# Scattering an expert's result one stretch earlier: behind the first gate/up unit instead of behind the last

## The chip, the cores and the metric

The kernel runs on one core of a Trainium2 chip. Its time is the device time of one execution in microseconds (us). The core has a matrix engine (TensorE), a vector engine (VectorE), an engine for functions (ScalarE), a general engine (GpSimd) and SyncE, which in this kernel issues all transfers from the chip's memory (DMA). In the profile they are PE, DVE, ACT, POOL and SP; PEld is TensorE's loading of weights, which can run beside its products. Each engine works through its own list of instructions in order, and engines meet only at semaphores.

## The reference

One layer of a decoder on 256 tokens of width 1024, all in float32: a gated mix of a short convolution and block attention, then a layer of 32 experts of which each token uses 4. Only the experts bear on this change:

```
hn = rmsnorm(h);  logits = hn @ router_w + router_b
top_val, top_idx = top_k(logits, 4);  top_w = softmax(top_val)
# for each expert e, over the tokens that chose it:
gu   = xb @ w_gate_up[e] + b_gate_up[e]          # 1024 -> 2048
gate = minimum(gu[:, :1024], 7);  up = clip(gu[:, 1024:], -7, 7)
act  = (up + 1) * (gate * sigmoid(1.702 * gate))
y    = act @ w_down[e] + b_down[e]               # 1024 -> 1024
h[tokens] += top_w * y
out = rmsnorm_final(h)
```

## The kernel before

The span has two parts. Up to about 313 us the mixers run: 44 units of weights, each split into a high and a low part. Then come the 32 experts, one after the other, each over up to 64 token slots. An expert's weights arrive as six transfers of 2 MB, four for gate and up and two for down, into a ring of ten buffers. SyncE issues the transfer into a buffer as soon as TensorE has counted the unit that used it before (`unit_used`).

The order of TensorE's work is written out by hand in `body` (from L710 on). For an expert `e` it is:

- the bias products of gate and up (L725);
- gate/up units 0 to 3 (L731), 16 products each; between units 1 and 2 it gathers the tokens of expert `e + 1` (L678), between units 2 and 3 it transposes them (L690);
- behind unit 3 the scatter of the expert before, `e - 1` (L696 and L698, in the helper `scatter`): eight products that add `y_hi` and `y_lo`, the two parts of that expert's weighted result, through the matrix `scat_sb` onto the tokens' rows in four banks of accumulators. Ahead of it stand the waits of `scatter_waits` (L806). Expert 0 has no expert before it and starts the four banks with the down bias instead (`start_result`, L668);
- the transposes of the activated values (L769), which wait for `act_ready`, then of the slot matrix (L775), and one-column products for the slot weights (L777);
- the two down units (L784).

VectorE and ScalarE work beside it. Gate goes through VectorE L1240, ScalarE's sigmoid L956 and VectorE L1243; up, once unit 3 is done, through VectorE L1245; L1249 multiplies the two and signals `act_ready`. After the down units ScalarE writes `y_hi` (L967, L969) and VectorE `y_lo` (L1256), half by half. ScalarE writes `scat_sb` at L964. The scatter of expert 31 stands in `finish`, behind everything.

Of the kernel before, what the change touches and what calls it, by code (L numbers as in the profile page):

```python
# [46 lines left out]
TT = SEQ // P  # L47
# [70 lines left out]
def build(nc, x, table, norm_mix_g, w_in, conv_w, w_conv_out, w_attn_out, w_out, norm_ffn_g, router_w,  # L118
          router_b, w_gate_up, b_gate_up, w_down, b_down, norm_final_g, out):
    with ExitStack() as ctx:  # L120
# [73 lines left out]
        def tb(name, lo=0, n=None):  # L194
            a, b = TABLE[name]
            return tab[:, a + lo:(b if n is None else a + lo + n)]
# [138 lines left out]
        def buffer_of(it, u):  # L335
            return buffers[BUFFER_ORDER[place(it, u)[0]]]

        def wait_expert_unit(eng, it, u):

            at, loads = place(it, u)  # L340
            eng.wait_ge(buffer_in[at], loads * 16)
# [164 lines left out]
        def _(pe):  # L506
# [150 lines left out]
            def flip_weights():  # L657
                pe.wait_ge(weighted, 1)
                for t in range(TT):
                    mm = pe.transpose(ps[0:EXPERTS, XG, t * P:(t + 1) * P], weight[:, t, :], tb("ident"))  # L660
                mm.then_inc(routed, 1)
# [9 lines left out]
            def gather(g, done):  # L671

                pe.wait_ge(onehot_ready, g)
                if not (isinstance(done, int) and done == 0):
                    pe.wait_ge(y_lo_ready, done * 2)
                for t in range(TT):
                    for n in range(2):
                        mm = pe.matmul(ps[n * SLOTS:(n + 1) * SLOTS, XG, :], onehot[:, t, :],  # L678
                                       n_tok[:, t, n * HALF:(n + 1) * HALF], start=(t == 0), stop=(t == TT - 1),
                                       skip_group_check=True)  # L680
                mm.then_inc(gathered, 1)

            def flip_gathered(g):
                if isinstance(g, int) and g == 1:
                    keep_busy(BUSY_STEP)
                pe.wait_ge(xg_ready, g)
                for c in range(2):
                    for r in range(2):
                        k = 2 * c + r
                        mm = pe.transpose(ps[:, XG_T, k * P:(k + 1) * P],  # L690
                                          xg_sb[:, 2 * c * P:2 * (c + 1) * P].rearrange("q (p r) -> q r p", r=2)[:, r, :],
                                          tb("ident"))
                mm.then_inc(xg_flipped, 1)

            def scatter(t, n, restart=False):
                pe.matmul(ps[:, 4 + 2 * t + n, :], scat_sb[:, t, :], y_hi[:, n, :],  # L696
                          start=restart, stop=False, skip_group_check=True)
                return pe.matmul(ps[:, 4 + 2 * t + n, :], scat_sb[:, t, :], y_lo[:, n, :],  # L698
                                 start=False, stop=True, skip_group_check=True)
# [10 lines left out]
            def body(r, e):  # L710
                it = r * EXPERTS + e
                g = r * (EXPERTS + 1) + e + 1
                first_expert = isinstance(it, int) and it == 0

                pe.wait_ge(bias_in, 16 * 4)
                pe.wait_ge(pick_ready, g)
                if not first_expert:
                    pe.wait_ge(scat_ready, it)
                if not isinstance(it, int):
                    pe.matmul(ps[:, GATE, 0:P], tb("ident"), tb("ident"), start=True, stop=True,  # L720
                              skip_group_check=True)
                for b in range(2):
                    for h in range(2):
                        rows = slice(b * 2 * EXPERTS, (b + 1) * 2 * EXPERTS)
                        pe.matmul(ps[h * SLOTS:(h + 1) * SLOTS, GATE + b, :], pick[rows, h, :], b_gu[rows, :],  # L725
                                  start=True, stop=False, skip_group_check=True)

                def gate_up(u, r2, b):
                    for h in range(2):
                        lo = r2 * 2 * D_FF + b * D_FF + h * HALF  # L730
                        mm = pe.matmul(ps[h * SLOTS:(h + 1) * SLOTS, GATE + b, :],  # L731
                                       xg_t[:, 2 * (u % 2) + r2, (u // 2) * SLOTS:(u // 2 + 1) * SLOTS],
                                       buffer_of(it, u)[:, lo:lo + HALF],
                                       start=False, stop=(u == GU_UNITS - 1 and r2 == 1), skip_group_check=True)
                    return mm

                pe.wait_ge(xg_t_ready, g)
                for u in range(GU_UNITS):
                    wait_expert_unit(pe, it, u)
                    if u < GU_UNITS - 1:  # L740
                        for r2 in range(2):
                            for b in range(2):
                                mm = gate_up(u, r2, b)
                    else:
                        for b in range(2):
                            for r2 in range(2):
                                mm = gate_up(u, r2, b)
                            if b == 0:
                                mm.then_inc(gate_summed, 1)
                    mm.then_inc(unit_used, 1)  # L750
                    if u == 0 and first_expert:
                        flip_weights()
                    if u == 1:
                        if first_expert:
                            pe.wait_ge(logit_step, 3)
                        gather(g + 1, it)
                    if u == 2:
                        flip_gathered(g + 1)

                if first_expert:  # L760
                    start_result()
                else:
                    scatter_waits(it)
                    for t in range(TT):
                        for n in range(2):
                            scatter(t, n)
                pe.wait_ge(act_ready, it + 1)
                for r2 in range(4):
                    mm = pe.transpose(ps[:, ACT_T, r2 * P:(r2 + 1) * P],  # L769
                                      act_sb.rearrange("q (p r) -> q r p", r=4)[:, r2, :], tb("ident"))  # L770
                mm.then_inc(act_flipped, 1)
                pe.wait_ge(whot_ready, it + 1)
                pe.wait_ge(up_ready, it + 1)
                for t in range(TT):
                    pe.transpose(ps[:, SCAT_T, t * P:(t + 1) * P], whot[:, t, :], tb("ident"))  # L775
                for t in range(TT):
                    mm = pe.matmul(ps[:, SCAT_T, SEQ:SEQ + 1], whot[:, t, :], weight[:, t, bass.ds(e, 1)],  # L777
                                   start=(t == 0), stop=(t == TT - 1), skip_group_check=True)
                mm.then_inc(scat_flipped, 1)

                def down(v, r2, n):
                    lo = r2 * D + n * HALF
                    h = r2 % 2
                    return pe.matmul(ps[h * SLOTS:(h + 1) * SLOTS, Y0 + n, :],  # L784
                                     act_t[:, r2, v * SLOTS:(v + 1) * SLOTS],
                                     buffer_of(it, GU_UNITS + v)[:, lo:lo + HALF],
                                     start=(v == 0 and r2 < 2), stop=(v == 1 and r2 >= 2), skip_group_check=True)

                pe.wait_ge(act_t_ready, it + 1)
                pe.wait_ge(xg_t_ready, g + 1)  # L790
                for v in range(DOWN_UNITS):
                    wait_expert_unit(pe, it, GU_UNITS + v)
                    if v == 0:
                        for q in range(2):
                            for n in range(2):
                                for h in range(2):
                                    mm = down(v, 2 * q + h, n)
                    else:
                        for n in range(2):
                            for r2 in range(4):  # L800
                                mm = down(v, r2, n)
                            if n == 0:
                                mm.then_inc(y0_summed, 1)
                    mm.then_inc(unit_used, 1)

            def scatter_waits(n):  # L806

                pe.wait_ge(y_hi_ready, 2 * n)
                pe.wait_ge(y_lo_ready, 2 * n)
                pe.wait_ge(scat_ready, n)  # L810
# [526 lines left out]
```

## Time and profile before

| | |
|---|---|
| median of 3 runs | 1243.6 us (1242.58 to 1243.87) |
| the profiled execution | 1240.74 us |
| its span | 1238.7 us |
| PE busy | 1202.9 us (97%) |
| PEld, DVE, ACT busy | 631.0, 351.5, 297.9 us (51%, 28%, 24%) |
| POOL busy | 150.3 us (12%) |
| memory read | 452.07 MB, 366 GB/s over the span |
| chain that ended last | PE 73%, DMA 19%, DVE 4% |

The span is the stretch that the profile covers; the execution's time is 2.0 us longer. Products on TensorE are pipelined and their ends are modelled, so "busy 97%" doesn't say how fast it works; starts that follow one another tell more. The granted clock is given as a share of 2.4 GHz: 1.00 is that level, 0.50 is 1.2 GHz, and values between are means over a stretch that has both.

### The profile page before, as it was taken

Reading aid. Unit: us, or ns where it says so; the run is one execution under the profiler, and the core shown is the slowest. Engines: PE = TensorE matmul, PEld = TensorE weight load, DVE = VectorE, ACT = ScalarE, POOL = GpSimd, SP = SyncE. Lnnn points to the kernel's source line nnn. Section 1 sums busy time; section 2 is a strip of 40 time slices with the busy share of each in tenths; the row PEclk is TensorE's granted clock in tenths of the full one; section 3 lists DMA queues with packets and bytes.
Section 4 is the critical chain, followed back from the end, with each engine's and each line's share of the span. In section 5 each row is a group of like instructions: output and inputs, shape, how many; then the busy total and the mean of one; then the engine's idle time right before and its main releaser. Section 6 shows DMA issues by size and latency. Waiting matters only on the chain.

```text
span 1238.7 us, 15506 instructions
## 1 busy us (share of the span) xinstructions
PE 1202.9 (97%) x6726; PEld 631.0 (51%) x6726; DVE 351.5 (28%) x657; ACT 297.9 (24%) x495; POOL 150.3 (12%) x57
## 2 busy tenths in 40 slices
PE   8999999999999999999999999999999999999996
PEld 8999899998333333334333333334333333333332
DVE  5757932375112111121112111122111111111113
ACT  5856444433111111111111111111111111111112
POOL 4553365752000000000000000000000000000000
PEclk9999999999999999999999999999999999999998
DMA  9955345657999999999999999999999999999994
GB/s 299 321 176 158 119 138 192 204 190 309 430 414 427 426 428 427 427 427 429 426 427 430 427 427 425 429 427 429 427 427 426 429 428 426 430 425 428 428 427 173
DMA packets 76630, 454.16 MB, mean 367 GB/s; under 512 B 5488, under 2 KB 50672, under 8 KB 51984
## 3 DMA queue, kind: packets, MB, share of 16 engines
q1 hardware_dynamic: 76560, 453.13, 89.8%
q8 instruction: 55, 0.90, 0.3%
q14 instruction: 15, 0.12, 0.0%
HBM read 452.07 MB, written 1.05 MB: 366 GB/s over the span
## 4 chain that ended last, share of the span: by engine, by line
PE 73%; DMA 19%; DVE 4%; ACT 2%; SPq 1%; issue 1%; DVEq 0%; ACTq 0%
PE ps L731 27%; DMA buffer<-in_w_gate_up 18%; PE ps L559 17%; PE ps L784 16%; PE ps L678 3%; PE ps L696 2%; PE ps L698 2%; PE ps L725 2%; PE ps L769 1%; PE ps L690 1%; ACT area_b L961 1%; DVE w_lo L1002 1%; DMA ring<-in_w_in 1%; ACT w_hi L838 0%; DVE rows L1077 0%
## 5 line engine op out<-in xcount | busy, mean ns | idle before, releaser
L731 PE MATMUL ps<-buffer,area_b 128*64 128x512 f32 x2048 | 462.9, 598 | 13.2 <-DMA buffer<-in_w_gate_up 13.2
L731 PEld LDWEIGHTS ps<-buffer,area_b 128*64 128x64 f32 x2048 | 141.0, 137 | 303.1 <-issue 273.2
L784 PE MATMUL ps<-buffer,area_b 128*64 128x512 f32 x1024 | 227.7, 597 | 3.6
L482 POOL TENSOR_TENSOR w_lo<-ring,w_hi 128x1024 fp32r<-128x1024 f32 x44 | 136.8, 3109 | 139.3 <-ACT w_hi L838 130.0
L559 PE MATMUL ps<-a_hi,w_hi 128*128 128x256 f32 x512 | 146.4, 286 | 4.0 <-DVE a_lo L1110 3.6
L1240 DVE TENSOR_SCALAR area_a<-ps 128x512 f32<-128x512 f32 x32 | 22.1, 691 | 448.2 <-PE ps L731 448.2
L559 PE MATMUL ps<-a_hi,w_lo 128*128 128x256 f32 x512 | 144.9, 283 | 0.0
L559 PE MATMUL ps<-a_lo,w_hi 128*128 128x256 f32 x512 | 144.9, 283 | 0.0
L784 PEld LDWEIGHTS ps<-buffer,area_b 128*64 128x64 f32 x1024 | 70.9, 137 | 134.8 <-issue 126.6
L1256 DVE SCALAR_TENSOR_TENSOR y_lo<-ps,w_slot,y_hi 128x512 fp32r<-128x512 f32 x64 | 48.0, 750 | 273.4 <-ACT y_hi L967 242.2
L838 ACT CAST w_hi<-ring 128x2048 fp32r<-128x2048 f32 x43 | 82.0, 1906 | 107.6 <-PE ps L559 104.5
L559 PEld LDWEIGHTS ps<-a_hi,w_hi 128*128 128x128 f32 x512 | 98.2, 192 | 6.2 <-DVE w_lo L1002 4.6
L559 PEld LDWEIGHTS ps<-a_lo,w_hi 128*128 128x128 f32 x512 | 98.2, 192 | 0.2 <-issue 0.2
L559 PEld LDWEIGHTS ps<-a_hi,w_lo 128*128 128x128 f32 x512 | 98.2, 192 | 0.0
L954 ACT COPY area_b<-ps 128x512 f32<-128x512 f32 x32 | 18.7, 585 | 297.0 <-PE ps L678 297.0
L1002 DVE TENSOR_TENSOR w_lo<-ring,w_hi 128x1024 fp32r<-128x1024 f32 x44 | 68.7, 1562 | 71.8 <-ACT w_hi L838 68.1
L956 ACT ACTIVATE area_a<-area_a 128x512 f32<-128x512 f32 x32 | 20.2, 630 | 201.0 <-DVE area_a L1240 201.0
L678 PE MATMUL ps<-n_tok,area_b 128*64 128x512 f32 x264 | 62.3, 592 | 0.0
L967 ACT ACTIVATE y_hi<-ps,w_slot 128x512 fp32r<-128x512 f32 x32 | 22.0, 687 | 164.7 <-PE ps L784 164.7
L696 PE MATMUL ps<-y_hi,scat_sb 128*128 128x512 f32 x128 | 53.7, 419 | 1.7 <-ACT y_hi L969 1.7
L698 PE MATMUL ps<-y_lo,scat_sb 128*128 128x512 f32 x128 | 50.3, 393 | 0.0
L696 PEld LDWEIGHTS ps<-y_hi,scat_sb 128*128 128x128 f32 x128 | 24.0, 187 | 31.9 <-issue 25.2
(165 smaller groups left out, 1001.8 us busy)
## 6 DMA issues: line engine op xcount, KB each, us to landing
buffer<-in_w_gate_up SPq DMA_DIRECT2D x128, 2048.0 KB, 33.0
buffer<-in_w_down SPq DMA_DIRECT2D x64, 2048.0 KB, 34.4
ring<-in_w_in SPq DMA_DIRECT2D x32, 1024.0 KB, 6.6
ring<-in_w_conv_out SPq DMA_DIRECT2D x4, 1024.0 KB, 5.2
ring<-in_w_attn_out SPq DMA_DIRECT2D x4, 1024.0 KB, 5.0
ring<-in_w_out SPq DMA_DIRECT2D x4, 1024.0 KB, 5.2
h_tok<-in_x SPq DMA_DIRECT2D x2, 512.0 KB, 4.0
out_hidden<-area_a SPq DMA_DIRECT2D x4, 256.0 KB, 2.9
```

What stands on the lines that cost most here:

```text
L482: pool.tensor_tensor(w_lo[:, n % AHEAD, UNIT // 2:], ring[:, n % RING, UNIT // 2:], w_hi[:, n % AHEAD, UNIT // 2:].bitcast(F32), ALU.subtr ...
L559: mm = pe.matmul(ps[:, bank, m * COLS:(m + 1) * COLS], left_op, right_op, start=(k + m + wp + xp == 0), stop=(k == KC - 1 and wp == 1), sk ...
L678: mm = pe.matmul(ps[n * SLOTS:(n + 1) * SLOTS, XG, :], onehot[:, t, :], n_tok[:, t, n * HALF:(n + 1) * HALF], start=(t == 0), stop=(t == T ...
L696: pe.matmul(ps[:, 4 + 2 * t + n, :], scat_sb[:, t, :], y_hi[:, n, :], start=restart, stop=False, skip_group_check=True)
L698: return pe.matmul(ps[:, 4 + 2 * t + n, :], scat_sb[:, t, :], y_lo[:, n, :], start=False, stop=True, skip_group_check=True)
L725: pe.matmul(ps[h * SLOTS:(h + 1) * SLOTS, GATE + b, :], pick[rows, h, :], b_gu[rows, :], start=True, stop=False, skip_group_check=True)
L731: mm = pe.matmul(ps[h * SLOTS:(h + 1) * SLOTS, GATE + b, :], xg_t[:, 2 * (u % 2) + r2, (u // 2) * SLOTS:(u // 2 + 1) * SLOTS], buffer_of(i ...
L784: return pe.matmul(ps[h * SLOTS:(h + 1) * SLOTS, Y0 + n, :], act_t[:, r2, v * SLOTS:(v + 1) * SLOTS], buffer_of(it, GU_UNITS + v)[:, lo:lo ...
L838: act.copy(w_hi[:, n % AHEAD, :], ring[:, n % RING, :]).then_inc(hi_done, 1)
L1002: dve.tensor_tensor(w_lo[:, n % AHEAD, 0:UNIT // 2], ring[:, n % RING, 0:UNIT // 2], w_hi[:, n % AHEAD, 0:UNIT // 2].bitcast(F32), ALU.sub ...
L1240: dve.tensor_scalar(gate_sb, ps[:, GATE, :], SWIGLU_LIMIT, None, ALU.min).then_inc(gate_ready, 1)
L1256: dve.scalar_tensor_tensor(out=y_lo[:, n, :], in0=ps[:, Y0 + n, :], scalar=w_slot[:, 0:1], in1=y_hi[:, n, :].bitcast(F32), op0=ALU.mult, o ...
```

## The change

The block that waits for the preceding expert's result and scatters it moves from behind the loop over the four gate/up units to the end of its first turn. No instruction is added or removed, and expert 0 keeps what it had. The other engines' lists are unchanged but for line numbers, which grow by one from L770 on.

```
                     mm.then_inc(unit_used, 1)
-                    if u == 0 and first_expert:
-                        flip_weights()
+                    if u == 0:
+                        if first_expert:
+                            flip_weights()
+                        else:
+                            scatter_waits(it)
+                            for t in range(TT):
+                                for n in range(2):
+                                    scatter(t, n)
...
                 if first_expert:
                     start_result()
-                else:
-                    scatter_waits(it)
-                    for t in range(TT):
-                        for n in range(2):
-                            scatter(t, n)
                 pe.wait_ge(act_ready, it + 1)
```

TensorE's list in expert 1, before, from its last gate/up unit (`buffer_54`) to the transposes of the activated values:

```order
L731 MATMUL ps<-buffer_54,area_b 64x512 [waits buffer_in9]
L731 MATMUL ps<-buffer_54,area_b 64x512 x7
L696 MATMUL ps<-y_hi,scat_sb 128x512 [waits scat_ready,y_lo_ready,y_hi_ready]
L698 MATMUL ps<-y_lo,scat_sb 128x512
L696 MATMUL ps<-y_hi,scat_sb 128x512
L698 MATMUL ps<-y_lo,scat_sb 128x512
L696 MATMUL ps<-y_hi,scat_sb 128x512
L698 MATMUL ps<-y_lo,scat_sb 128x512
L696 MATMUL ps<-y_hi,scat_sb 128x512
L698 MATMUL ps<-y_lo,scat_sb 128x512
L769 MATMUL ps<-tab,area_a 128x128 [waits act_ready]
L769 MATMUL ps<-tab,area_a 128x128 x3
```

The eight scatter products stand between the last unit and the instruction that waits for `act_ready`. The same place in the changed kernel:

```order
L731 MATMUL ps<-buffer_54,area_b 64x512 [waits buffer_in9]
L731 MATMUL ps<-buffer_54,area_b 64x512 x7
L770 MATMUL ps<-tab,area_a 128x128 [waits act_ready]
L770 MATMUL ps<-tab,area_a 128x128 x3
L776 MATMUL ps<-tab,area_b 128x128 [waits up_ready,whot_ready]
```

Nothing stands between the unit and that wait any more. TensorE's list in expert 1, before, over its first two units (`buffer_58` and `buffer_55`) and the gather behind them:

```order
L725 MATMUL ps<-tab,area_a 64x512 x3
L731 MATMUL ps<-buffer_58,area_b 64x512 [waits buffer_in6,xg_t_ready]
L731 MATMUL ps<-buffer_58,area_b 64x512 x7
L731 MATMUL ps<-buffer_55,area_b 64x512 [waits buffer_in7]
L731 MATMUL ps<-buffer_55,area_b 64x512 x7
L678 MATMUL ps<-n_tok,area_b 64x512 [waits y_lo_ready,onehot_ready]
```

The two units followed each other directly. In the changed kernel:

```order
L731 MATMUL ps<-buffer_58,area_b 64x512 x7
L696 MATMUL ps<-y_hi,scat_sb 128x512 [waits scat_ready,y_lo_ready,y_hi_ready]
L698 MATMUL ps<-y_lo,scat_sb 128x512
L696 MATMUL ps<-y_hi,scat_sb 128x512
L698 MATMUL ps<-y_lo,scat_sb 128x512
L696 MATMUL ps<-y_hi,scat_sb 128x512
L698 MATMUL ps<-y_lo,scat_sb 128x512
L696 MATMUL ps<-y_hi,scat_sb 128x512
L698 MATMUL ps<-y_lo,scat_sb 128x512
L731 MATMUL ps<-buffer_55,area_b 64x512 [waits buffer_in7]
L731 MATMUL ps<-buffer_55,area_b 64x512 x7
```

The scatter, with its three waits, now parts the two units.

## Rows read from the trace of the kernel before

**Rows 1.** The page: granted clock (tenths) and transfer rate, 40 slices of the span.

```profile
PEclk9999999999999999999999999999999999999998
GB/s 299 321 176 158 119 138 192 204 190 309 430 414 427 426 428 427 427 427 429 426 427 430 427 427 425 429 427 429 427 427 426 429 428 426 430 425 428 428 427 173
```

**Rows 2.** Table by stage: length, PE, PEld, DVE, ACT, POOL busy (count), clock, DMA share, GB/s.

```profile
800.00:900.00 100.00, 99.54 (x482) 38.78 (x480) 18.53 (x42) 15.11 (x31) 0.00 (x0) 1.00 1.01 428
...
1000.00:1100.00 100.00, 95.56 (x460) 36.85 (x456) 18.54 (x42) 14.97 (x30) 0.00 (x0) 1.00 1.01 427
```

**Rows 3.** Chain of waits in order of time: start us, length us, engine, what.

```profile
343.48 1.02 PE ps L725 x8
...
353.24 3.43 PE ps L731 x16
357.34 3.58 PE ps L731 x16
...
817.78 1.02 PE ps L725 x8
...
975.36 3.65 PE ps L731 x16
...
1034.09 3.65 PE ps L731 x16
...
1218.86 7.11 PE ps L784 x32
```

**Rows 4.** Transfers: issues by line, KB each, median us from issue to landing.

```profile
buffer<-in_w_gate_up SPq DMA_DIRECT2D x128, 2048.0 KB, 33.0
```

**Rows 5.** Timeline of one expert behind unit 3: start, length, engine, line, operation.

```profile
807.12 0.69 DVE L1243 TENSOR_TENSOR area_a<-area_a 128x512 f32<-128x512 f32 x1 [0.77 <-ACT area_a L956]
...
807.26 0.50 PE L696 MATMUL ps<-y_hi,scat_sb 128*128 128x512 f32 x1
...
807.59 0.40 PE L698 MATMUL ps<-y_lo,scat_sb 128*128 128x512 f32 x1
...
808.52 0.69 DVE L1249 SCALAR_TENSOR_TENSOR area_a<-area_a 128x512 f32<-128x512 f32 x1
...
808.99 0.39 PE L698 MATMUL ps<-y_lo,scat_sb 128*128 128x512 f32 x1
...
809.26 0.56 PEld L769 LDWEIGHTS ps<-tab,area_a 128*128 128x128 f32 x4 [0.32 <-DVE area_a L1249]
...
810.69 7.09 PE L784 MATMUL ps<-buffer,area_b 128*64 128x512 f32 x32
```

**Rows 6.** The same timeline over units 0 to 3 of the next expert.

```profile
818.62 0.75 DVE L1256 SCALAR_TENSOR_TENSOR y_lo<-ps,w_slot,y_hi 128x512 fp32r<-128x512 f32 x1 [0.97 <-ACT y_hi L969]
...
818.73 7.09 PE L731 MATMUL ps<-buffer,area_b 128*64 128x512 f32 x32
...
831.57 0.20 PEld L731 LDWEIGHTS ps<-buffer,area_b 128*64 128x64 f32 x4
831.57 3.65 PE L731 MATMUL ps<-buffer,area_b 128*64 128x512 f32 x16
```

**Rows 7.** TensorE's timeline at two idle stretches; stages there: length, busy (count), clock.

```profile
1153.10 5.35 PE L731 MATMUL ps<-buffer,area_b 128*64 128x512 f32 x16 [1.75 <-DMA buffer<-in_w_gate_up]
...
1227.63 0.47 PE L696 MATMUL ps<-y_hi,scat_sb 128*128 128x512 f32 x1 [1.69 <-ACT y_hi L969]
...
1154.00:1155.00 1.00, 1.00 (x6) 0.50 0.96 410
...
1227.00:1228.00 1.00, 0.37 (x2) 1.00 0.00 0
```

**Rows 8.** TensorE's timeline and clock in expert 0, behind its last gate/up unit.

```profile
333.55 0.94 PE L769 MATMUL ps<-tab,area_a 128*128 128x128 f32 x4
...
335.49 8.00 PE L784 MATMUL ps<-buffer,area_b 128*64 128x512 f32 x32
...
334.00:336.00 2.00, 2.00 (x11) 0.50 1.08 459
```

## The prediction

> **What bounds the kernel now.** I began with the slices of the whole span: from the tenth slice on the transfers run at 424 to 430 GB/s and the granted clock stands at 9 or more tenths [rows 1]. So the expert phase could be bound by the transfers alone. The table by stage corrects that: from 800 to 900 us TensorE is busy 99.54 of 100 us, from 1000 to 1100 us only 95.56, at the same 427 to 428 GB/s [rows 2]. Two limits follow one another. The chain of waits shows where they change. The bias products at L725 open each expert; they stand at 343.48 us (expert 1) and at 817.78 us, 17 experts later: (817.78 - 343.48) / 17 = 27.90 us an expert, with TensorE alone on the chain. Late in the phase the same unit of gate/up products stands at 975.36 and, two experts later, at 1034.09 us: 29.37 us an expert, and the chain goes to DMA between them [rows 3]. The early experts live off buffers that were filled ahead; later that lead is gone and the transfers set the pace. A transfer lands 33.0 us after its issue, so several stand in the queue at any time [rows 4].
>
> With no wait, expert 31 would have ended at 343.48 + 31 x 27.90 = 1208.4 us. Its last down product ends at 1218.86 + 7.11 = 1225.97 us [rows 3]. The difference, 17.6 us, is what waiting costs the kernel now (one fall of the clock in it, below). It is also all the slack that added TensorE work may use.
>
> **What the change removes.** Behind the last gate/up unit of experts 1 to 31 it takes away eight scatter products and their three waits. The timeline of one expert shows what lies beside them [rows 5]. The first product starts at 807.26 us, as the unit ends. The transposes at L769 behind them start at 809.26 us, and not because the scatter is done: they wait for VectorE's product at L1249. VectorE starts L1243 at 807.12 us, does L1245 next, and runs L1249 from 808.52 for 0.69 us, to 809.21; none of the three waits for the scatter. So the eight products cover a wait that remains: when they go, L769 still starts 2.00 us after the unit. Gain from the removal: 0. Bounds: L769 can start earlier by 0 to 2.00 us; nothing in the rows shortens the VectorE chain, so I take 0.
>
> **What it adds.** The eight products now stand between unit 0 and unit 1. There TensorE has work without a gap, so they add their own length. Steps between starts: 0.33 us for the first, then (808.99 - 807.59) / 6 = 0.233 us, so 0.33 + 7 x 0.233 = 1.96 us [rows 5]. A change of form also costs when the 64-column products start again: a unit that follows one without a break takes 3.43 us, one that follows the transposes of L690 takes 3.58 us [rows 3]. I add that 0.15 us: 2.11 us an expert. The lower bound is eight steps of 0.233 us with no cost of the change of form: 1.86 us. The upper bound is the sum of the modelled lengths as if none overlapped, 0.50 + 7 x 0.40 = 3.30 us. The steps overlap in the rows, so 2.11 is the value.
>
> The Trainium skill ("TensorE: Matmul & The Clock Gate", section "Step-by-step: what each phase is for") says that TensorE's queue can pull a weight load ahead of products in flight. By that rule the 0.15 us would vanish and the time below would be 31 x 0.15 = 4.7 us less. In this trace the load for the unit behind the transposes starts at 831.57 us, together with its first product [rows 6], so here I go by the row.
>
> **The moved waits.** At its new place the scatter waits for `y_hi`, `y_lo` and `scat_sb` of the expert before. The last of these is VectorE's L1256, which ends at 818.62 + 0.75 = 819.37 us, while unit 0 begins at 818.73 us [rows 6] and takes 3.43 us at least. There are 2.8 us to spare: cost 0. If that cover went, units 1 to 3 and the gather would queue behind the wait, and the cost would be what is late beyond 2.8 us. No DMA is moved. SP's refills wait for the units' count, so those released by units 1 to 3 are issued 2.11 us later in the expert; at 33.0 us from issue to landing [rows 4] that eats lead only if TensorE is the faster side, and at 30 us an expert it no longer is. Expert 0 and the last scatter at the end keep their places.
>
> **The sum without a clock effect.** An expert takes 27.90 + 2.11 = 30.01 us on TensorE, more than the 29.37 us that the transfers need, so the waits for data go and TensorE sets the end. Expert 31 ends at 343.48 + 31 x 30.01 = 1273.8 us, 47.8 us after the present 1225.97. What follows it is unchanged. On the profiled execution's 1240.74 us that makes 1288.5 us.
>
> **The new gap and the clock.** Where the scatter stood, TensorE now idles 2.00 us in every expert, and what follows is short: transposes and one-column products. The trace has two idle stretches nearly that long [rows 7]. One, of 1.75 us, ends at 1153.10 us: the granted clock falls to 0.50, the 1.2 GHz level of 2.4, and the unit behind it takes 5.35 instead of 3.65 us. The other, of 1.69 us, ends at 1227.63 us with the clock still at 1.00. One of two; I take it so here: 15.5 of the 31 new gaps are followed by a fall. The price of one at just this place is in expert 0, where the clock stands at 0.50 from 334 to 336 us, as the transposes of L769 begin: from 333.55 to the end of the down products at 335.49 + 8.00 it takes 9.94 us, against 810.69 + 7.09 - 809.26 = 8.52 us at full clock [rows 5, 8]. That is 1.42 us. So 15.5 x 1.42 = 22.0 us more, and TensorE alone sets the end, so all of it counts. 1288.5 + 22.0 = 1310.5 us. The bounds are no fall (0) and one in every expert at the dearer price of 1.70 us (52.7 us).
>
> The median of the runs shown is 1243.6 us, 2.9 us above the profiled execution. That spread arises where the kernel waits for transfers, which I expect to go, so I don't add it.
>
> **Rivals.**
> - *No fall of the clock.* For it: from 1000 to 1100 us TensorE idles 4.4 us in all and the clock stays at 1.00 [rows 2], and the idle 1.69 us did no harm either. Against it: the 1.75 us, and the light work that follows each new gap. 1288.5 us.
> - *A fall in every expert.* For it: the gap comes back at the same place each time, and is longer than the one that was followed by a fall. Against it: the 1.69 us. 1288.5 + 31 x 1.42 = 1332.5 us, 1341 at 1.70. The Trainium skill (same page, section "HAM oscillation — how this bites in real kernels") describes a loop in which a wait in each turn throttles TensorE again in each turn; by that, this is the case.
> - *A cheaper insertion, no fall.* At 1.86 us an expert: 31 x 1.86 - 17.6 = 40.1, so 1280.8 us; any saving on the VectorE chain lowers it further, by up to the 2.00 us of the bound above.
> - *Not slower.* The place is L769. If the VectorE chain ended early enough for the gap to shrink from 2.00 to 0.46 us, an expert would grow by only 17.6 / 31 = 0.57 us, the transfers would still set the end, and the time stays near 1241 us. That is the deciding point. Against it: the three VectorE instructions run at their own pace and the change touches none of them.
>
> **How the numbers follow.** Falls in a part of the experts: 0.58, with a range of its own of 1303 to 1318 us. No fall: 0.20. A fall in every expert: 0.12. Cheaper insertion: 0.06. Not slower: 0.04. The range of 1284 to 1328 us takes in the first two and leaves out the other three, 0.2 together, save a few mixtures. A measurement of this kernel can tell about 0.2% from no change. By these cases slower has 0.96; the last case is split between the same, 0.02, and faster, 0.02, since it may also give back a little.
>
> **What would show it.** In the profile after: L725 to L725 of 30.0 us where no fall comes and about 31.4 where one does, with no steady 29.4 late; about 2.0 us of TensorE idle before the transposes in each expert, put down to VectorE's L1249 (now a line lower); no wait for scatter at its new place; almost no wait for gate/up buffers; the granted clock under 1.00 in stretches of 20 us for about half of the experts. An expert's length under 29.4 us, or a gap well under 2 us, would make the prediction wrong.

## The result and the profile after

The changed kernel takes 1321.99 us in the median of 4 runs (1318.59 to 1323.45), the kernel before 1243.73 us. The ratio is 1.0627, with a 95% interval of 1.0605 to 1.065: 78 us slower. The profiled execution took 1323.45 us, with a span of 1321.4 us. So the time lies in the forecast range and on the forecast side, 11.5 us above the forecast 1310.5 and above the range of 1303 to 1318 us that the likeliest case had for itself.

The page after, its lines on the engines, the granted clock and the transfer rate in 40 slices, and the transfers' time to landing (they answer to [rows 1, 4]):

```profile
PE 1240.3 (94%) x6726; PEld 645.1 (49%) x6726; DVE 350.0 (26%) x657; ACT 298.6 (23%) x495; POOL 151.3 (11%) x57
...
PEclk9999999999999999899999999998999999999898
...
GB/s 300 295 179 142 122 160 191 223 250 368 411 403 419 400 419 396 381 397 400 418 421 401 421 400 419 402 417 382 400 399 421 404 408 403 417 400 417 387 120 33
...
buffer<-in_w_gate_up SPq DMA_DIRECT2D x128, 2048.0 KB, 9.7
```

The transfers are slower than before (381 to 421 GB/s in slices 11 to 38, where 425 to 430 stood but for one slice of 414), but they are not late: one lands 9.7 us after its issue, where it was 33.0. The queue is short because SyncE waits for buffers to come free: its waits for TensorE's gate/up and down products come to 890 us, 801 us before. The slices of the clock show little; a finer table is needed (below).

The waits after, of TensorE's products and weight loads for work that moved or gained a wait (in all, times, longest; us):

```profile
PEld ps L770 <- DVE area_a L1250: 87.5, 31, 2.8
PE ps L770 <- DVE area_a L1250: 60.2, 31, 1.9
```

There were 13.2 us of waits for gate/up buffers on TensorE before, and the list of after has none. In their place stands a wait of 1.94 us in each of 31 experts, all put down to VectorE's last product of the activation. No wait of TensorE for `y_lo` appears at the scatter's new place.

The timeline of TensorE after, over two experts (they answer to [rows 5, 6, 8]):

```profile
616.11 1.09 PE L770 MATMUL ps<-tab,area_a 128*128 128x128 f32 x4 [1.94 <-DVE area_a L1250]
...
618.20 7.82 PE L785 MATMUL ps<-buffer,area_b 128*64 128x512 f32 x32
625.95 1.09 PE L725 MATMUL ps<-tab,area_a 64*64 64x512 f32 x8
626.97 3.65 PE L731 MATMUL ps<-buffer,area_b 128*64 128x512 f32 x16
630.55 0.50 PE L696 MATMUL ps<-y_hi,scat_sb 128*128 128x512 f32 x1
...
632.29 0.40 PE L698 MATMUL ps<-y_lo,scat_sb 128*128 128x512 f32 x1
632.62 3.65 PE L731 MATMUL ps<-buffer,area_b 128*64 128x512 f32 x16
...
647.63 0.75 PE L770 MATMUL ps<-tab,area_a 128*128 128x128 f32 x4 [1.94 <-DVE area_a L1250]
...
649.05 7.09 PE L785 MATMUL ps<-buffer,area_b 128*64 128x512 f32 x32
656.07 1.09 PE L725 MATMUL ps<-tab,area_a 64*64 64x512 f32 x8
...
686.16 1.09 PE L725 MATMUL ps<-tab,area_a 64*64 64x512 f32 x8
```

The scatter starts as soon as unit 0 ends and holds unit 1 up until 632.62 us. From 656.07 to 686.16 us, where the clock stays up, is one expert: 30.09 us. The gap at 616.11 us is as long as the one at 647.63, but behind it the transposes take 1.09 instead of 0.75 us and the down products 7.82 instead of 7.09. The clock is the difference, as the stages around the two gaps show (length, busy time and count of PE, PEld, DVE, ACT and POOL, granted clock, DMA share, GB/s):

```profile
615.00:616.00 1.00, 0.00 (x0) 0.00 (x0) 0.89 (x3) 0.00 (x0) 0.00 (x0) 1.00 0.96 410
616.00:617.00 1.00, 0.89 (x5) 0.89 (x6) 0.27 (x3) 0.00 (x0) 0.00 (x0) 0.65 1.13 475
617.00:618.00 1.00, 1.00 (x7) 1.00 (x6) 0.00 (x0) 0.59 (x1) 0.00 (x0) 0.50 0.92 328
...
648.00:650.00 2.00, 1.88 (x16) 1.23 (x16) 0.00 (x0) 0.99 (x3) 0.00 (x0) 1.00 0.97 377
```

The spacings of L725, read from the same timeline, give the length of experts 1 to 30:

```
30.09 to 30.12 us   13 experts   no fall of the clock behind the gap
31.49 to 31.61 us   14 experts   one fall, about 1.44 us more
33.16 to 33.18 us    3 experts   one fall and a longer stretch at the lower level, 3.07 us more
expert 31: fall, down products 7.83 us
```

A long stretch looks like this in TensorE's timeline and the clock (the stages with TensorE alone: length, busy, clock, DMA share, GB/s):

```profile
1234.01 1.13 PE L770 MATMUL ps<-tab,area_a 128*128 128x128 f32 x4 [1.94 <-DVE area_a L1250]
...
1236.14 9.45 PE L785 MATMUL ps<-buffer,area_b 128*64 128x512 f32 x32
...
1235.00:1236.00 1.00, 1.00 (x7) 0.50 1.05 442
...
1239.00:1240.00 1.00, 1.00 (x4) 0.50 1.15 492
...
1241.00:1242.00 1.00, 1.00 (x8) 1.00 0.15 66
```

Where the 82.7 us between the two profiled executions (1323.45 and 1240.74) come from: the scatter adds 30.09 - 27.90 = 2.19 us an expert, 31 x 2.19 = 67.9; the wait for transfers and the one fall that it replaces give 17.6 back; the 18 falls take about 14 x 1.44 + 3 x 3.07 + 1.4 = 30.8; expert 1 begins 1.4 us later (344.81 against 343.41 us), before anything that moved; in the traces of the eight other kernels it begins between 343.06 and 346.93 us, so this is spread between executions. 67.9 - 17.6 + 30.8 + 1.4 = 82.5 us.

### The profile page after: what moved, and what is told of

Read it like the earlier page. It is cut to its first block, busy times and chain, and to the rows that moved or that the text cites. A ratio compares the mean times of both kernels' runs of the same rounds, so it can differ in the third digit from the quotient of the medians.

```text
span 1321.4 us, 15506 instructions
## 1 busy us (share of the span) xinstructions
PE 1240.3 (94%) x6726; PEld 645.1 (49%) x6726; DVE 350.0 (26%) x657; ACT 298.6 (23%) x495; POOL 151.3 (11%) x57
## 4 chain that ended last, share of the span: by engine, by line
PE 85%; DVE 10%; ACT 3%; issue 1%; DMA 1%; SPq 0%; DVEq 0%; ACTq 0%
PE ps L731 30%; PE ps L785 19%; PE ps L559 17%; PE ps L678 4%; PE ps L696 3%; PE ps L725 2%; PE ps L698 2%; PE ps L770 2%; PE ps L690 2%; DVE area_a L1250 2%; DVE area_a L1241 2%; DVE area_a L1244 2%; ACT area_a L957 1%; DVE area_a L1246 1%; PE ps L778 1%
## 5 line engine op out<-in xcount | busy, mean ns | idle before, releaser
L731 PE MATMUL ps<-buffer,area_b 128*64 128x512 f32 x2048 | 466.0, 597 | 0.0
L785 PE MATMUL ps<-buffer,area_b 128*64 128x512 f32 x1024 | 251.1, 647 | 1.7
L1241 DVE TENSOR_SCALAR area_a<-ps 128x512 f32<-128x512 f32 x32 | 22.1, 692 | 498.7 <-PE ps L731 498.7
L770 PE MATMUL ps<-tab,area_a 128*128 128x128 f32 x128 | 27.3, 344 | 60.2 <-DVE area_a L1250 60.2
L770 PEld LDWEIGHTS ps<-tab,area_a 128*128 128x128 f32 x128 | 18.9, 211 | 88.2 <-DVE area_a L1250 87.5
```

The lines of the kernel that those rows point to most:

```text
L731: mm = pe.matmul(ps[h * SLOTS:(h + 1) * SLOTS, GATE + b, :], xg_t[:, 2 * (u % 2) + r2, (u // 2) * SLOTS:(u // 2 + 1) * SLOTS], buffer_of(i ...
L770: mm = pe.transpose(ps[:, ACT_T, r2 * P:(r2 + 1) * P], act_sb.rearrange("q (p r) -> q r p", r=4)[:, r2, :], tb("ident"))
L785: return pe.matmul(ps[h * SLOTS:(h + 1) * SLOTS, Y0 + n, :], act_t[:, r2, v * SLOTS:(v + 1) * SLOTS], buffer_of(it, GU_UNITS + v)[:, lo:lo ...
L1241: dve.tensor_scalar(gate_sb, ps[:, GATE, :], SWIGLU_LIMIT, None, ALU.min).then_inc(gate_ready, 1)
```

## The experiments

My theory after the result (theory A below) had two parts: the scatter adds its length in front of unit 1 while the wait that it covered stays (lost cover), and the idle gap lets the clock fall. The rivals were a cost of parting the units or of changing the form of the products (theory B), slower transfers (theory C), and something at the scatter's new place (theory D). All eight kernels were timed in three rounds beside the kernel before, which took 1242.19 us with the two filled kernels, the one without the wait and the one with four products moved, and 1242.39 us with the other four. The ratios are to these.

**The gap filled.** The scatter stays behind unit 0; idle products, whose result nobody reads, stand in the gap, eight of them or four.

```
                 if first_expert:
                     start_result()
+                else:
+                    for i in range(8):          # or range(4)
+                        pe.matmul(ps[:, XG, :], scat_sb[:, i % TT, :],
+                                  y_hi[:, (i // TT) % 2, :],
+                                  start=True, stop=True, ...)
                 pe.wait_ge(act_ready, it + 1)
```

> Change: the scatter stays behind unit 0; behind unit 3, where TensorE now idles, eight idle products of the scatter's form write a bank that nobody needs there. Theory A (lost cover plus clock: the scatter adds its own length in front of unit 1, the VectorE chain behind unit 3 is uncovered, and the idle gap lets the granted clock fall): the gap is filled, the expert stays at 30.1 us, no fall follows, so the 30.8 us of falls go: about 1323.4 - 30.8 = 1292.6 us, granted clock 1.00 but for the fall in expert 0. Theory B (the extra beyond the plain sum comes from parting the units and from changes of form on TensorE, not from the idle gap): at least 1322 us, since there are more changes of form. Theory C (the slower transfers, 380 to 420 instead of 427 GB/s, set the end): stays at 1322 us.

> As fill8 with four idle products, so that about half of the gap stays idle (about 1.0 us an expert). Theory A with falls that need the whole gap: no fall, 1293 us. Theory A with falls that any gap brings in proportion to its length: half of them, about 1307 us. Theories B and C: 1322 us or more.

Measured: 1292.18 us with eight (ratio 1.0404, 1.0386 to 1.0421) and 1291.8 us with four (1.0393, 1.0375 to 1.041). More work on TensorE made the changed kernel about 30 us faster. TensorE's timeline with four shows why (start, length, what, idle before):

```profile
727.80 1.20 PE L770 MATMUL ps<-y_hi,scat_sb 128*128 128x512 f32 x4
729.81 0.75 PE L774 MATMUL ps<-tab,area_a 128*128 128x128 f32 x4 [0.81 <-DVE area_a L1254]
...
731.24 4.08 PE L789 MATMUL ps<-buffer,area_b 128*64 128x512 f32 x18
```

Here L770 are the idle products and L774 the transposes. The wait for VectorE still ends the gap; what is left of it, 0.81 us, is followed by no fall in any of the experts: the 30 spacings of L725 from expert 1 on are 30.08 to 30.12 us. The 30.2 us between 1321.99 and 1291.8 (28.7 us if each is set against the kernel before timed beside it) are the falls, against 30.8 worked out above from the slowest of the four runs. That settles the share of the clock. The short products behind the gap are the same here, so they alone don't bring the falls. It speaks against the theory of changes of form, which asked for more than 1322 us. It speaks as much against the transfers: the page with four idle products has them at 410 to 424 GB/s in slices 11 to 38 and landing 10.2 us after issue, again waiting for buffers, and the time still falls.

**The insertion alone.** The kernel before, with its scatter behind unit 3, and eight idle products added between units 0 and 1 behind the same three waits.

```
-                    if u == 0 and first_expert:
-                        flip_weights()
+                    if u == 0:
+                        if first_expert:
+                            flip_weights()
+                        else:
+                            scatter_waits(it)
+                            for i in range(8):
+                                pe.matmul(ps[:, XG, :], ...)   # as above
```

> Change: the kernel before, its scatter still behind unit 3, with the three waits and eight idle products of the scatter's form added between units 0 and 1 (into a bank that the gather overwrites). One part alone: the insertion without the removal. Theory A (the insertion costs its length, the removal gives back nothing): the same 30.1 us an expert as the changed kernel with its gap filled, about 1292 us, no fall of the clock but the one in expert 0. Theory B (the removal saves something that the idle gap hides): more than 1292 us by what it saves, up to 31 x 2.0 = 62 us.

Measured: 1292.79 us (1.0401, 1.0384 to 1.0418), 30.09 to 30.12 us an expert. Adding the products at the new place and leaving the old ones where they were costs within 1 us what moving them costs without the falls. The thirteen experts of the changed kernel without a fall, which have nothing behind unit 3, are as long (30.09 to 30.12 us). So taking the products away from behind unit 3 gave back nothing: they had been free there. In TensorE's timeline of this kernel L757 are the idle products, and no idle bracket stands ahead of the transposes at L775:

```profile
712.15 2.14 PE L757 MATMUL ps<-y_hi,scat_sb 128*128 128x512 f32 x8
714.22 3.65 PE L731 MATMUL ps<-buffer,area_b 128*64 128x512 f32 x16
...
727.21 0.50 PE L696 MATMUL ps<-y_hi,scat_sb 128*128 128x512 f32 x1
...
729.22 0.75 PE L775 MATMUL ps<-tab,area_a 128*128 128x128 f32 x4
```

**The wait taken away.** The transposes behind unit 3 read tokens that are there long before, in place of the activated values.

```
-                pe.wait_ge(act_ready, it + 1)
+                pe.wait_ge(gate_ready, it + 1)
                 for r2 in range(4):
                     mm = pe.transpose(ps[:, ACT_T, r2 * P:(r2 + 1) * P],
-                                      act_sb.rearrange(...)[:, r2, :], tb("ident"))
+                                      xg_sb.rearrange(...)[:, r2, :], tb("ident"))
```

> Change: the scatter stays behind unit 0; the transposes behind unit 3 read the gathered tokens, which are there long before, instead of the activated values, so they need not wait for VectorE's last product (the down product then works on other numbers, and the output is not the reference's). The waits for the sigmoid's input and for up stay. Theory A: the gap shrinks from 1.94 to about 0.5 us (what is left of the wait for up), an expert takes about 30.1 - 1.4 = 28.7 us, less than the transfers need, no fall follows, and the time goes back to 1243 to 1250 us although the scatter still parts units 0 and 1. Theory B: the parting still costs, 1290 us or more. Theory C: 1322 us.

Measured: 1247.19 us (1.0038, 1.0026 to 1.005). The scatter still parts units 0 and 1, and nearly the whole loss is gone. TensorE's timeline:

```profile
704.34 3.65 PE L731 MATMUL ps<-buffer,area_b 128*64 128x512 f32 x16
707.93 0.75 PE L770 MATMUL ps<-tab,area_b 128*128 128x128 f32 x4
709.22 0.41 PE L776 MATMUL ps<-tab,area_b 128*128 128x128 f32 x2 [0.55 <-DVE area_a L1246]
...
716.92 1.09 PE L725 MATMUL ps<-tab,area_a 64*64 64x512 f32 x8
```

The transposes follow the unit at once; a wait of 0.55 us for up is left, an expert takes 28.63 us, and nothing falls. The slack rule gives 31 x (28.63 - 27.90) - 17.6 = 5.0 us over the kernel before, and 1247.19 - 1242.19 is 5.0 us.

**A part of the scatter moved.** Four of the eight products, then two of them, stand behind unit 0; the others stay behind unit 3.

```
+                            scatter_waits(it)
+                            for q in range(2):          # or range(1)
+                                scatter(q // 2, q % 2)
...
                 if first_expert:
                     start_result()
+                else:
+                    for q in range(2, 4):               # or range(1, 4)
+                        scatter(q // 2, q % 2)
```

> Change: four of the eight scatter products behind unit 0, the other four behind unit 3 as before. Theory A: insertion 0.33 + 3 x 0.233 + 0.15 + 0.08 = 1.26 us an expert, of which 17.6 us in all is absorbed by the slack against the transfers: 31 x 1.26 - 17.6 = 21.5, so about 1264 us; the idle gap is about 1.0 us, with few falls. A theory without slack (each product moved costs in proportion, 78 us for eight): about 1283 us.

> Change: two of the eight scatter products behind unit 0, six behind unit 3. Theory A: 0.33 + 0.233 + 0.15 + 0.08 = 0.79 us an expert, 31 x 0.79 - 17.6 = 6.9 us over the kernel before, about 1249 us; the transfers nearly set the end again. A theory without slack: 1242 + 31 x 0.79 = 1267 us.

Measured: 1263.68 us for four (1.0172, 1.0155 to 1.0189) and 1249.17 us for two (1.0054, 1.0035 to 1.0073). The experts are 29.18 and 28.71 us long, and the same rule gives 31 x 1.28 - 17.6 = 22.1 and 31 x 0.81 - 17.6 = 7.5 us, where 21.5 and 6.8 were measured against the shared runs of before. A theory without slack asked for 1283 and 1267 us. So the 17.6 us read from the chain of waits is the slack indeed, and it is spent before an expert reaches the transfers' 29.37 us: with experts of 28.7 us no wait for a buffer is left in TensorE's list of waits, the buffers filled ahead last to the end, and TensorE sets it alone.

**Other places.** The whole scatter behind unit 2, and the whole scatter inside unit 3, between its gate half and its up half.

```
                     if u == 2:
+                        if not first_expert:
+                            scatter_waits(it)
+                            for t in range(TT):
+                                for n in range(2):
+                                    scatter(t, n)
                         flip_gathered(g + 1)
...
                             if b == 0:                  # the other kernel: in unit 3
                                 mm.then_inc(gate_summed, 1)
+                                if not first_expert:
+                                    scatter_waits(it)
+                                    ...
```

> Change: the whole scatter stands behind unit 2 instead of behind unit 0 (ahead of the transposes of the gathered tokens). Theory A (any place before the end of unit 3 that is not under the uncovered wait costs the same): the same 2.0 us gap, about 30.1 us an expert without a fall and falls in some 18 experts, 1315 to 1325 us; the change of form shares its cost with the transposes, so perhaps 3 us less. Theory D (what is lost lies at the new place: the wait for the preceding expert's y_lo or the parting of units 0 and 1): back towards 1243 to 1290 us.

> Change: the scatter stands inside unit 3, between its gate half and its up half, so that the chain of gate (limit, sigmoid, product) runs beside it and only up's limit and the last product, 0.68 and 0.69 us with their starts, remain behind the unit. Theory A: the gap is 1.5 to 1.7 us instead of 1.94, an expert 29.7 to 29.9 us, without falls 1280 to 1286 us, with falls in a part of the experts up to 1315. Theory D: as unit2, back towards 1243.

Measured: 1314.02 us behind unit 2 (1.0577, 1.0559 to 1.0594) and 1312.11 us inside unit 3 (1.0562, 1.0544 to 1.0579). The new place matters little, so theory D falls. Behind unit 2 an expert without a fall takes 29.74 to 29.77 us, 0.34 less than behind unit 0: 10.5 us in all where I had expected some 3 from sharing the change of form with the transposes, and the time is 1 us under the range I gave; 20 of experts 1 to 30 are 31.15 to 31.24 us long, in a pattern of two with a fall and one without. Inside unit 3 the gap is indeed shorter. TensorE's timeline there:

```profile
703.48 0.75 PE L769 MATMUL ps<-tab,area_a 128*128 128x128 f32 x4 [1.60 <-DVE area_a L1249]
...
704.90 8.78 PE L784 MATMUL ps<-buffer,area_b 128*64 128x512 f32 x32
...
734.92 0.39 PE L769 MATMUL ps<-tab,area_a 128*128 128x128 f32 x1 [1.60 <-DVE area_a L1249]
```

It is 1.60 us long, and the clock falls behind it still: 8.78 us for the down products, and spacings of 29.74 or 31.24 to 31.45 us. The shorter gap saves 30.09 - 29.75 = 0.34 us an expert, 10.5 us in all; 1321.99 - 1312.11 = 9.9 us came of it (8.5 us if each is set against the kernel before timed beside it). That is near the upper end of what I had expected, since the falls stayed.

None of these kernels beats the one before. In each of them an expert is longer than 27.90 us, by 0.73 us or more, and only 17.6 us of that in all is taken up by the waits for transfers that go.

## Why the prediction was right, and where it was not

- *Two limits, one behind the other; 17.6 us of slack.* Right (the transfers ran at 425 to 430 GB/s from the eleventh slice on, with one of 414, not at 424 to 430 from the tenth); the kernels with two and with four products moved, and the one without the wait, come out by this rule to within 0.7 us.
- *Removal gives back nothing.* Right: the transposes wait 1.94 us of idle in each of 31 experts for the same VectorE product, and the insertion alone costs as much as the move without falls.
- *Insertion, 2.11 us.* 2.19 us measured, 31 x 0.08 = 2.5 us of the miss. The working took the change of form at the end of the products as 0.15 us of a slower unit 1. Its row of 3.43 us is that of unit 2, which stands behind the gather and ahead of the transposes, so it isn't the plain unit that I took it for. The timeline of after has the cost in two other places: 3.58 us pass from the start of unit 0 to the first scatter product, where in the kernel before 32 unbroken products take 6.92 us (818.73 to 825.65 us), so 3.46 for 16; and unit 1 starts 0.33 us after the last product's start, where I had counted one step of 0.233.
- *The Trainium skill's rule on early weight loads* ("TensorE: Matmul & The Clock Gate", "Step-by-step: what each phase is for"), by which the time would have been 4.7 us less: it did not show at the change of form. The timeline of after has the weight load of unit 1 at 632.62 us, in the same moment as its first product, although the scatter's own loads run beside the products ahead of them, as that rule has it:

```profile
632.07 0.19 PEld L698 LDWEIGHTS ps<-y_lo,scat_sb 128*128 128x128 f32 x1
632.29 0.40 PE L698 MATMUL ps<-y_lo,scat_sb 128*128 128x512 f32 x1
632.62 0.20 PEld L731 LDWEIGHTS ps<-buffer,area_b 128*64 128x64 f32 x4 [0.36 <-issue]
```

- *The moved waits cost nothing.* Right; no wait for `y_lo` at the new place.
- *The falls, 15.5 at 1.42 us, 22.0 us.* This is the step that failed in size. There are 18, and three of them hold the clock down twice as long, so they cost 30.8 us; the kernel with the gap half filled puts it at 29 to 30. "One of two" rested on two idle stretches only, and the price on one fall; that 18 came so near to 15.5 is luck. This step makes 8.8 of the 13.0 us between 1310.5 and the profiled execution's 1323.45. With the 2.5 us of the insertion and the later start of expert 1, 1.4 us, 12.7 of them are found.
- *The range of the likeliest case, 1303 to 1318 us,* was too narrow: it allowed the number of falls to vary by about five, and no price other than 1.42.
- *The spread of the runs, 2.9 us, not added* because it was to go with the waits for transfers: those waits went, and the runs still lie between 1318.59 and 1323.45 us. The reason given was wrong.
- *Rivals.* No fall (1288.5 us) is what the filled gap shows, at 1292. A fall in every expert did not come: the gap of 1.94 us was followed by a fall in 18 of 31 experts. The loop of the Trainium skill ("TensorE: Matmul & The Clock Gate", "HAM oscillation — how this bites in real kernels"), in which the clock falls in every turn, has longer waits than this gap; to carry it over to 1.94 us was a step of the prediction's own, and it held in 18 of 31 turns. The expected 31.4 us with a fall was 31.5. The cheaper insertion of 1.86 us came at another place, behind unit 2, and with falls.

## What to carry to other kernels

A piece of work that stands in front of a wait may be free where it is. Before it is moved, read what the next instruction waits for: if that is another engine's chain, as here, the move can add the full length at the new place and leave an idle gap at the old one. Then ask of the gap what the clock does behind it; if a gap can't be avoided, idle products in a spare bank may pay, as the four here that brought about 30 of the 78 us back.

## What the runs showed of the hardware that I had not expected

- Idle gaps of 0.55 and 0.81 us in each expert were followed by no fall of the clock; gaps of 1.60 and of 1.94 us were, in more than half of the experts but not in all (18 of 31 inside unit 3, 18 of 31 behind unit 0, 21 of 31 behind unit 2). An idle gap isn't needed for a fall: in expert 0 of the kernel before the clock falls with no idle ahead of it [rows 8]. What decides between a fall and none stays open.
- In 3 of 18 cases the clock stayed at 1.2 GHz for over 6 us instead of some 3, at a cost of 3.07 us in place of 1.44. In these three the clock fell earliest: the transposes take 1.13 us, in all other experts at most 1.09. So the short products fill the start of the stretch; whether that is the cause wasn't tested and stays open.
- Behind unit 2 the scatter is 0.34 us an expert cheaper than behind unit 0. Its timeline shows the change of form shared with the transposes: unit 2 takes 3.54 us up to the first scatter product, as it took up to the transposes alone, the transposes start 0.24 us after the last scatter product, and unit 3 follows their start after 0.56 us, where it was 0.67. That makes 1.96 - 0.11 = 1.85 us for the scatter.
